# First weight block fetched between the input's two halves, and the first two projection tiles started on the first half

### What does this kernel compute?

```python
def rms_norm(x, w):
    x32 = x.astype(f32)
    y = x32 * lax.rsqrt(jnp.mean(x32 * x32, axis=-1, keepdims=True) + EPS)
    return (y * w.astype(f32)).astype(x.dtype)

def first_block(x, rel_bias, norm1_w, w_in, ...):
    h = rms_norm(x, norm1_w[l])                  # x: 1 x 512 x 1024
    cols = split_cols(h @ w_in[l], IN_SIZES)     # w_in: 1024 x IN_COLS
    ...
    m_cq, m_ckv, m_kr = cols[11:14]              # m_cq: 192 columns, m_kr: 32
    n_g = cols[10]                               # 12 columns
    ...
    # four mixers on these columns, output projection, FFN;
    # then a second block with its own projections, attention, memory and FFN
```

### What was edited?

The first weight block is issued right after the input's first half and the gains, ahead of the input's second half. Tiles cq0 and cq1 get PSUM banks 4 and 5 instead of the next ones of the rotation 0 to 3 (later tiles move two places in that rotation). TensorE takes two steps of cq0 before the square sums 2 and 3 and the turning of the second half, two more behind it, then four steps of cq1, and the later steps afterwards, with the square sums placed between them. ScalarE rounds the two weight parts among its work on the first half; GpSimd makes their low parts before it waits for the input's second half. The number of products, bytes and copies is unchanged.

```diff
-        plan("cq0", "dve")
+        plan("cq0", "dve", in_bank=4)
         plan_bias(0, "strip")
-        plan("cq1", "dve")
+        plan("cq1", "dve", in_bank=5)
...
         @block.sync
         def _(eng):
-            for half in range(2):
+            def fetch_input(half):
+
                 ds = slice(half * S, (half + 1) * S)
                 eng.dma_start(x_tok[:, :, ds], A["x"][0].rearrange("(t p) d -> p t d", p=P)[:, :, ds]).then_inc(x_in[half], 16)
-                if half == 0:
-                    eng.wait_ge(cols_zero, 1)
-                    dst, src = gain_load
-                    eng.dma_start(dst, src).then_inc(gain_in, 16)
-            eng.dma_start(rel_sb[0:32, :], A["rel_bias"]).then_inc(rel_in, 16)
...
-            for i in range(len(loads)):
+            fetch_input(0)
+            eng.wait_ge(cols_zero, 1)
+            dst, src = gain_load
+            eng.dma_start(dst, src).then_inc(gain_in, 16)
+            fetch(0)
+            fetch_input(1)
+            eng.dma_start(rel_sb[0:32, :], A["rel_bias"]).then_inc(rel_in, 16)
+            for i in range(1, len(loads)):
...
             nc.gpsimd.memset(small[:, 60:62], 0.0)
+            split_weights(eng, "cq1")
             eng.wait_ge(x_in[1], 16)
             eng.dma_start(hot_sb, A["hot"]).then_inc(hot_in, 16)
             split_weights(eng, "ckv")
...
@@ tensor
-            square_sum(eng, 2)
-            square_sum(eng, 3)
-            for k in range(4, 8):
-                turn_input(k)
-                if k > 5:
-                    square_sum(eng, k - 2)
...
-            features("cq0", big="in1")
+            features("cq0", big="in1", ks=(0, 1))
+            square_sum(eng, 2)
+            square_sum(eng, 3)
+            for k in range(4, 8):
+                turn_input(k)
+            features("cq0", big="in1", ks=(2, 3))
+            square_sum(eng, 4)
+            features("cq1", 108, ks=range(4))
+            square_sum(eng, 5)
+            features("cq0", big="in1", ks=range(4, 8))
             square_sum(eng, 6)
             square_sum(eng, 7)
             bias_tables(0, "strip")
-            features("cq1", 108)
+            features("cq1", 108, ks=range(4, 8))
...
@@ scalar
+            for k in range(2):
+                taken(eng, f"x{k}")
+                big_square(eng, "in1", k)
+            round_weights(eng, "cq0")
+            eng.wait_ge(cols_out, 1)
             for k in range(4):
                 taken(eng, f"x{k}")
+                gained_high(eng, "in1", k)
+                if k == 1:
+                    round_weights(eng, "cq1")
+            for k in range(2, 4):
                 big_square(eng, "in1", k)
-            eng.wait_ge(cols_out, 1)
-            for k in range(4):
-                gained_high(eng, "in1", k)
             for k in range(4, 8):
                 taken(eng, f"x{k}")
+                gained_high(eng, "in1", k)
                 big_square(eng, "in1", k)
-                gained_high(eng, "in1", k)
-                if k > 5:
-                    round_weights(eng, f"cq{k - 6}")
             in_factor(eng)
```

### What did one profiled run look like?

One profiled execution on the slowest core, in us unless ns is written; L12 is line 12 of the kernel. 1 busy time (PEld: TensorE's weight loads), 2 busy tenths in 40 slices (PEclk: granted clock), 3 DMA queues, 4 the chain that ended last, 5 costly groups with the idle time before them and its releaser, 6 DMA issues.

```text
span 1871.2 us, 20986 instructions
## 1 busy us (share of the span) xinstructions
PE 1804.7 (96%) x8117; PEld 1377.3 (74%) x8117; DVE 965.1 (52%) x1718; ACT 687.4 (37%) x1235; POOL 207.2 (11%) x166
## 2 busy tenths in 40 slices
PE   7999999999999999999999999998998999999997
PEld 4568566566888888887666688883877888888885
DVE  4464555444563333347545588874445565556333
ACT  3243233553423333234453555543324422223222
POOL 2252100001200000020000133320200200000002
PEclk9999999899999999999999899998999999999998
DMA  6244101113333223223211011111420222322321
GB/s 179 77 128 135 46 23 46 45 57 101 121 95 109 90 91 112 91 90 102 68 46 50 29 57 57 57 46 45 158 91 22 90 91 94 109 91 96 106 69 45
DMA packets 122371, 152.23 MB, mean 81 GB/s; under 512 B 8827, under 2 KB 110609, under 8 KB 121762
## 3 DMA queue, kind: packets, MB, share of 16 engines
q1 hardware_dynamic: 119410, 138.10, 23.2%
q0 software_dynamic: 2288, 10.71, 1.7%
q10 hardware_dynamic: 576, 2.10, 0.3%
HBM read 144.90 MB, written 6.00 MB: 81 GB/s over the span
## 4 chain that ended last, share of the span: by engine, by line
PE 91%; DVE 4%; ACT 2%; issue 2%; DMA 1%; POOL 1%; POOLq 0%; ACTq 0%; DVEq 0%
PE bank L1850 49%; PE bank L1884 15%; PE bank L1202 3%; PE bank L1590 3%; PE bank L1153 2%; PE bank L2090 2%; PE bank L2093 2%; PE bank L2205 2%; PE bank L1064 2%; PE bank L2176 1%; PE bank L763 1%; PE bank L1072 1%; PE bank L1293 1%; PE bank L1623 1%; PE bank L1979 1%
## 5 line engine op out<-in xcount | busy, mean ns | idle before, releaser
L1850 PE MATMUL bank<-act_high,w_high 128*128 128x512 f32 x1360 | 554.4, 408 | 13.0 <-issue 4.6
L1850 PE MATMUL bank<-act_high,w_low 128*128 128x512 f32 x1360 | 534.4, 393 | 0.0
L1850 PE MATMUL bank<-act_low,w_high 128*128 128x512 f32 x1360 | 533.9, 393 | 0.0
L637 ACT ACTIVATE w_high<-ring 128x1024 fp32r<-128x1024 f32 x222 | 234.4, 1057 | 679.0 <-PE bank L1850 464.2
L661 DVE TENSOR_TENSOR w_low<-ring,w_high 128x1024 fp32r<-128x1024 f32 x202 | 254.5, 1261 | 221.3 <-ACT w_high L637 221.3
L1850 PEld LDWEIGHTS bank<-act_high,w_high 128*128 128x128 f32 x1360 | 257.9, 190 | 80.3 <-issue 21.9
L1850 PEld LDWEIGHTS bank<-act_high,w_low 128*128 128x128 f32 x1360 | 257.4, 189 | 55.6
L1850 PEld LDWEIGHTS bank<-act_low,w_high 128*128 128x128 f32 x1360 | 258.2, 190 | 51.4 <-issue 3.4
L1884 PE MATMUL bank<-act_high,w_high 128*128 128x512 f32 x416 | 162.2, 390 | 2.3 <-DVE arena L3051 1.2
L1884 PE MATMUL bank<-act_high,w_low 128*128 128x512 f32 x416 | 162.0, 389 | 0.0
L1884 PE MATMUL bank<-act_low,w_high 128*128 128x512 f32 x416 | 162.0, 389 | 0.0
(11 more groups left out here) (327 smaller groups left out, 2224.5 us busy)
## 6 DMA issues: line engine op xcount, KB each, us to landing
ring<-in_ffn_w SPq DMA_DIRECT2D x32, 1024.0 KB, 5.3
ring<-in_w_in SPq DMA_DIRECT2D x28, 1024.0 KB, 5.3
ring<-in_w_up SPq DMA_DIRECT2D x22, 1024.0 KB, 5.1
ring<-in_w_down SPq DMA_DIRECT2D x11, 1024.0 KB, 4.9
ring<-in_w_mem_kv SPq DMA_DIRECT2D x8, 1024.0 KB, 5.3
ring<-in_cmp_w SPq DMA_DIRECT2D x4, 1024.0 KB, 7.7
ring<-in_w_out SPq DMA_DIRECT2D x4, 1024.0 KB, 5.4
ring<-in_w_mix_out SPq DMA_DIRECT2D x4, 1024.0 KB, 5.3
```

The lines of the kernel that those rows point to most:

```text
L637: nc.scalar.activation(part(w_high, name), raw_part(name), ACT.Copy).then_inc(w_rounded, 1)
L1850: last = nc.tensor.matmul(b[0:rows, :], w[:, k, 0:rows], a, start=k == 0 and n == 0, stop=k == KT - 1 and n == 2)
```

### What were the times without the change?

| | before |
|---|---|
| median of three executions | 1871.72 us |
| the profiled execution's own time | 1873.03 us |
| its span | 1871.2 us |
| TensorE busy | 1804.7 us (96%) |
| VectorE, ScalarE, GpSimd busy | 965.1, 687.4, 207.2 us |
| chain that ended last, by engine | TensorE 91%, VectorE 4%, ScalarE 2%, issue 2%, DMA 1% |
| mean granted TensorE clock | 0.978 |
| DMA over the span | 81 GB/s mean |

### What happened to the run time?

Change in run time: -0.39%.

The changed kernel took 1861.97 us (median of five executions, 1860.14 to 1865.76) where the kernel before took 1869.43 us (five, 1866.27 to 1872.93): a ratio of 0.9961, 95% interval 0.9942 to 0.9979, so 7.3 us less, between 3.9 and 10.8. The forecast was 1866.4 us, 5.3 us under the 1871.72 us that it started from.

What follows compares the result with a forecast made beforehand. TensorE was taken to carry the chain: 9.3 us of lateness before the bias product minus 3.4 us of new gaps gives 5.9, less half a microsecond, from 1871.72 us to 1866.4 us, 8 in 10 between 1862.5 and 1870.3.

Steps and rivals of the forecast that it cites:

- The weights' wait: TensorE idles 4.28 us before cq0 at 24.13 us, awaiting GpSimd's low part of the weights; cq0 would start near 14.5.
- the half microsecond taken off: Deduction from the 5.9 us gain for small waits of the shifted banks and the later rounding.
- The new gaps: New TensorE waits from 12.1 to 14.5 us and about 0.9 us before square sum 2, behind ScalarE; 3.4 us lost.
- The low clock at the start: TensorE at 1.2 GHz after idleness, products from 24.13 to 30.22 us at 0.43 us spacing, not 0.23; about 2.9 us lost.
- The sum: At the bias product, 41.31 us before: 9.3 us of lateness removed minus 3.4 of new gaps, 5.9 us earlier.
- The one in which the gaps lower the clock near 17 us: Clock stays low until 30 us, second input half comes late; costs 7 us or more; slower was given 0.04.
- The milder one: One spell of low clock at the start as before, leaving about 3 us of gain; no chance of its own given.

### Why was the prediction right in direction and wrong in its range?

**What the gain is.** The change gains 7.3 us (3.9 to 10.8) in the first set of executions and 6.0 us (3.6 to 8.2) in a second; the forecast was 5.3. The main cause is the start of the kernel. TensorE stands still less ahead of the first projection tiles (6.4 us in each of three traces with the old start; 4.5, 2.0 and 2.6 us with the changed one), and on average it loses less there to spells, which are stretches in which the granted clock is at its lower level of 1.2 GHz. Over the same three traces each the first product of the fwd bias table, which stands behind the same work, came at 41.3, 39.9 and 40.9 us with the old start and at 38.9, 35.9 and 34.5 us with the changed one. (One trace of the old start has the two tiles in other PSUM banks; one of each three has 2.66 us of extra sums behind the start, which are taken off.) The means, 40.7 and 36.4 us, lie 4.3 us apart: 3.4 by less standing still, 0.9 by the clock. Over 50 executions before and 13 after, the mean time fell by 5.5 us: span times granted clock by 2.9 us and the time lost to the clock by 2.6 us.

**The weights' wait: right.** It was said that the first projection tile, cq0, could start at 14.5 us rather than 24.1; it started at 14.77. Fetching and splitting the weights early was not enough by itself: with that alone, TensorE's order as before, the kernel took as long as before (ratio 1.000, within 2.1 us), since TensorE then stood still for 4.18 us ahead of the square sums instead. The dealt out steps of the two tiles have to fill that wait. The other PSUM banks by themselves gave a ratio of 1.000 as well (0.999 to 1.001), so the half microsecond taken off for them and for the later rounding is not seen.

**The new gaps: right in their sum, wrong in part of their cause.** They were put at 3.4 us in all and measured 3.03 + 1.42 = 4.45 us in the profiled execution, 2.04 and 2.62 us in two more traces, 3.0 in the mean. The second was looked for ahead of a square sum, behind ScalarE; where it came, once in three traces, it stood ahead of cq0's second step, behind VectorE. What was left out is that GpSimd's split now runs at the same time as VectorE's low parts of the input, and that VectorE is slowed by it: four took 5.58, 4.17 and 5.19 us instead of 2.74. With GpSimd's second split held back until they were done they took 2.98 us. The Trainium skill has the rule (SBUF — State Buffer, Who interferes with whom): a VectorE instruction with two SBUF inputs contends with a GpSimd instruction that reads SBUF. These instructions read the input and its high part from SBUF, and by these numbers the traces agree. In the time of the kernel nothing of it can be measured: with the split held back it took 5.8 us less than before (3.5 to 8.0), the change 6.0 to 7.3.

**The low clock at the start: the step that failed.** The sum counted 2.9 us for a spell that would go. In the profiled execution it did not; it came 7 us earlier, from 16.2 to 23.0 us, and cost 2.96 us where the old one cost 3.03 (half of the time that TensorE worked in it). So this pair of traces shows a lead of only 2.38 us at the fwd bias product, against the 5.9 of the sum. That this was one draw and no constant was seen later: three traces of the changed start lost 2.96, 1.68 and 0 us to the clock, three of the old one 3.03, 1.44 and 3.01. The right term was thus about 1, the difference of the means 2.5 and 1.5, and not 2.9. That the clock there is worth something was shown apart from the change: with six useless sums in the two gaps of the kernel before, no spell was on record at the start and it took 2.1 us less (0.4 to 3.5). The Trainium skill (TensorE: Matmul & The Clock Gate, What's actually happening) says that how many products run cold at a kernel's start differs from run to run; the traces agree: 14, 6 and 14 of cq0's products ran at the slower pace in the three of the old start.

**The rivals.** The one in which the gaps lower the clock near 17 us was told of as the way to 1874 us. Its first half came true in the profiled execution to within a microsecond, its second did not: the spell ended at 23 us and not at 30. The milder one, a spell of low clock as before and about 3 us of gain, is what the profiled execution did at its start, with its lead of 2.38 us.

**The range: too narrow, and centred too high.** The time fell 0.5 us under the lower end, 1862.5. The term of the low clock does not explain that, as it erred the other way: with 1 in its place the sum gives 4.0 us and not 5.9. Two other things did it. The start was a median of three, 1871.72; 50 further executions of that kernel have a median of 1868.1, with single ones from 1866.1 to 1872.6. And the range left out that each execution has its own spells at a few places where TensorE stands still in part (near 67, 200, 1270 and 1437 us, 1.6 to 3 us each; from 195 to 205 us it was busy for 8.3 of the 10). These make 4.9 of the 7.2 us between the two profiled spans, and they fall differently in two traces of the same changed kernel. That the forecast gain of 5.3 us lies inside both measured intervals is therefore in part luck: its path gave 4.3 at the start.

**What stays open.** 4.3 us of lead at the start against a gain of 6.0 (3.6 to 8.2): the rest is inside the intervals. Behind the first fwd bias product five traces with TensorE's old order took 1825.3 to 1829.9 us, 1827.4 in the mean, and five with the new one 1823.7 to 1830.1 us, 1826.5 in the mean. The 0.9 us between the means is small beside either spread, so the traces show no part of the body in the gain. There is one hint the other way. Three extra sums of 2.66 us behind the start cost 4.7 us without the change (2.6 to 6.7) and took away all but 1.1 us of the change's gain (3.0 less to 0.7 more), in each case some 2 us more than they take. That a body which starts later meets more low clock would explain it, and so would chance. One trace per kernel does not settle it, nor what sets off the spell at the start: it was missing with the gaps filled, but also in one trace of the changed start with its gap of 2.62 us.

### What carries over to other kernels?

A late operand is worth fetching early only if the engine that waits has something to do until its next input comes; look at which wait ends last once the first is gone. Before a term such as "the low clock goes" is put in a sum, ask what the engine will do just before and during the stretch, and take only part of it, since a stretch of low clock may just move. A starting time that is a median of three can be off by half of the effect: here it was 3.7 us above the median of fifty. And where two single traces differ by little, line them up product by product: a lead that grows only inside stretches of low clock is more likely the execution's than the change's, and a second trace of the same kernel tells.

### What did the runs show of the hardware?

- The place and length of low clock spells differ between executions of one program: 16.2 to 23.0 us in one trace of the change, 14.7 to 18.1 in another. Outside them the timings repeat: the products that the kernel before ran from 480 to 880 us, where no trace has a spell, took 400.08 to 400.15 us in all ten traces.
- TensorE worked at less than full pace in some traces before the first record of its clock, although the granted clock reads 1.00 there: the first four records of square sums took 1.88 us where the record begins by 10.0 us, 2.50 where it begins at 11.3 and 3.14 where it begins at 12.7.
- VectorE's multiply and subtract on two SBUF inputs took 0.74 to 0.75 us alone and up to 2.5 us beside a GpSimd subtraction, which is slowed less: GpSimd's subtraction of 128x864 took 2.01 us alone and 2.05 and 2.58 us beside VectorE's in two traces.
